# A hybrid attention and convolution layer on eight cores: the loads at the start paced by x, the rotary step rebuilt without GpSimd, a fifth convolution chunk moved beside q/k/v, and the order of the attention step changed

**Profile.** How to read it: one execution, slowest core, us unless ns; L and a number is a source line. 1 busy time by engine, 2 the same in 40 slices (tenths; PEclk the granted TensorE clock), 3 DMA queues, 4 the chain that set the end, 5 groups by cost and what they waited for, 6 DMA issues and landing times.

```text
span 966.7 us, 16322 instructions; the slowest of 8 cores (961.6 to 966.7 us)
## 1 busy us (share of the span) xinstructions
PE 802.8 (83%) x5112; PEld 411.9 (43%) x5112; DVE 528.8 (55%) x871; ACT 347.7 (36%) x735; POOL 145.8 (15%) x194
## 2 busy tenths in 40 slices
PE   0378899988888869877776777776999999999998
PEld 0333444443343334544444444434444444444443
DVE  1256467799999995356555555554322323233343
ACT  2577555545444444444433334342111111111000
POOL 3000034554554450000000000000000000000000
PEclk9988999999999979999998999986999999999999
DMA  8934060150050056019011000024502222110594
GB/s 161 233 116 136 12 86 10 17 84 1 1 89 1 0 84 104 12 24 163 2 23 23 6 1 1 2 34 109 93 13 38 44 44 45 23 22 1 207 311 156
DMA packets 24595, 61.22 MB, mean 63 GB/s; under 512 B 3968, under 2 KB 4864, under 8 KB 23808
## 3 DMA queue, kind: packets, MB, share of 16 engines
q0 software_dynamic: 12240, 26.40, 18.1%
q1 hardware_dynamic: 12272, 33.79, 11.6%
HBM read 77.00 MB, written 13.51 MB: 94 GB/s over the span
## 4 chain that ended last, share of the span: by engine, by line
PE 60%; DVE 17%; issue 11%; ACT 5%; DMA 4%; DVEq 1%; POOL 1%; SPq 0%; ACTq 0%; POOLq 0%
PE p_pair L556 25%; PE p_pair L428 10%; PE p_pair L492 8%; PE p_pair L569 6%; PE p_pair L444 6%; DMA s_xbuf<-xin 4%; DVE s_tC L874 3%; PE p_pair L521 2%; DVE s_qn L843 2%; DVE s_za L914 2%; DVE s_ssq L831 1%; PE p_pair L477 1%; DVE s_ybuf L811 1%; DVE s_qT L899 1%; DVE s_ybuf L772 1%
## 5 line engine op out<-in xcount | busy, mean ns | idle before, releaser
L428 PE MATMUL p_pair<-s_xnT,s_ring 128*128 128x512 bf16 (+2 forms) x1280 | 268.9, 363 | 35.7 <-ACT s_xnT L594 29.4
L428 PEld LDWEIGHTS p_pair<-s_xnT,s_ring 128*128 128x128 bf16 x1280 | 116.9, 103 | 146.9 <-issue 52.5
L556 PE MATMUL p_pair<-s_xnT,s_ring 128*128 128x512 bf16 (+1 forms) x640 | 132.8, 352 | 1.2 <-DVE s_qT L899 1.2
L492 PE MATMUL p_pair<-s_xnT,s_wza 128*128 128x256 bf16 (+1 forms) x576 | 77.7, 297 | 64.5 <-DVE s_za L914 61.5
L444 PE MATMUL p_pair<-s_wqkv,s_xnT 128*128 128x512 bf16 x416 | 99.3, 383 | 19.0 <-DVE s_qn L843 19.0
L492 PEld LDWEIGHTS p_pair<-s_xnT,s_wza 128*128 128x128 bf16 x576 | 57.0, 107 | 83.4 <-issue 72.6
L556 PEld LDWEIGHTS p_pair<-s_xnT,s_ring 128*128 128x128 bf16 x640 | 58.9, 99 | 62.5 <-issue 3.1
L1017 POOL TENSOR_TENSOR s_tS<-s_qn,s_tab 128x512 f32<-128x512 f32 (+1 forms) x52 | 66.7, 1282 | 114.7 <-DVE s_qn L843 114.7
L702 ACT ACTIVATE s_PT<-p_pair 128x1024 bf16<-128x1024 f32 x66 | 67.3, 1020 | 38.2 <-PE p_pair L477 36.6
L978 POOL DMA_DIRECT2D s_ring<-w_g x32 | 16.9, 528 | 392.6 <-PE p_pair L428 226.0
L948 DVE TENSOR_TENSOR s_m<-s_sgb,p_pair 128x512 f32<-128x512 f32 (+1 forms) x40 | 24.3, 608 | 88.8 <-PE p_pair L556 88.2
(11 more groups left out here) (98 smaller groups left out, 959.5 us busy)
## 6 DMA issues: line engine op xcount, KB each, us to landing
s_xbuf<-xin SPq DMA_DIRECT2D x18, 512.0 KB, 5.9
s_xo<-xin SPq DMA_DIRECT2D x17, 512.0 KB, 6.7
y<-s_xo SPq DMA_DIRECT2D x34, 256.0 KB, 3.7
s_ring<-w_b POOLq DMA_DIRECT2D x32, 256.0 KB, 6.0
s_ring<-w_g POOLq DMA_DIRECT2D x32, 256.0 KB, 4.5
s_wqkv<-w_qkv POOLq DMA_DIRECT2D x6, 512.0 KB, 29.5
s_wza<-w_za POOLq DMA_DIRECT2D x8, 256.0 KB, 5.9
s_wo<-w_o POOLq DMA_DIRECT2D x2, 1024.0 KB, 16.4
```

The costliest lines, as they stand in the source:

```text
L428: ins = e.matmul(o, lhsT=ring[ch % RING][:, kk, :], rhs=xnT[:, kk, c0:c0 + width], start=(kk == 0), stop=(kk == 7))
L492: ins = e.matmul(bank(ZA_BANK)[:, j * w:(j + 1) * w], lhsT=wza[j0 + j][:, k, :], rhs=xnT[:, k, c0:c0 + w], start=(k == 0), stop=(k == 7))
L556: ins = e.matmul(o, lhsT=ring[ch % RING][:, k, :], rhs=src[:, k, c0:c0 + w], start=(k == 0), stop=(k == 7))
```

**Old kernel.**

| | us |
|---|---|
| median of 3 runs (lowest to highest) | 967.76 (967.54 to 968.61) |
| the profiled execution, its time | 968.13 |
| its span on the slowest core | 966.7 |
| busy in it: TensorE / VectorE / ScalarE / GpSimd | 802.8 / 528.8 / 347.7 / 145.8 |

**Reference program.**

```python
def _rms_norm(x, w):
    xf = x.astype(jnp.float32)
    r = lax.rsqrt(jnp.mean(xf * xf, axis=-1, keepdims=True) + EPS)
    return (xf * r).astype(x.dtype) * w.astype(x.dtype)

def _rope(x, pos):
    ...
    return jnp.concatenate([x1 * cos - x2 * sin, x2 * cos + x1 * sin], axis=-1).astype(x.dtype)

def _causal_conv(u_ext, w):
    ...

def _layer(h, pos, valid, conv_prefix, attend, norm_w, w_in, q_norm_w, k_norm_w, sinks,
           conv_w, w_proj_a, w_proj_b, w_out):
    n, t, _ = h.shape
    xn = _rms_norm(h, norm_w)
    p = jnp.einsum('ntd,de->nte', xn, w_in)
    q, k, v, z_a, b, c, hc, z_b, g_a, g_b = jnp.split(p, _split_points(), axis=-1)
    q = _rope(_rms_norm(q.reshape(n, t, N_HEADS, HEAD_DIM), q_norm_w), pos)
    k = _rope(_rms_norm(k.reshape(n, t, N_KV_HEADS, HEAD_DIM), k_norm_w), pos)
    v = v.reshape(n, t, N_KV_HEADS, HEAD_DIM)
    o_a = attend(q, k, v, sinks)
    u = jnp.where(valid[None, :, None], c * hc, 0)
    u_ext = jnp.concatenate([conv_prefix.astype(u.dtype), u], axis=1)
    o_b = b * _causal_conv(u_ext, conv_w)
    br_a = jnp.einsum('nte,ed->ntd', o_a * jax.nn.silu(z_a), w_proj_a)
    br_b = jnp.einsum('nte,ed->ntd', o_b * jax.nn.silu(z_b), w_proj_b)
    mixed = jax.nn.sigmoid(g_a) * br_a + jax.nn.sigmoid(g_b) * br_b
    return h + jnp.einsum('ntd,de->nte', mixed, w_out), k, v, u_ext
```

**Patch.**

- Start: four of the first eight weight chunks wait until four x units are normed, and the q/k/v weights until 10 and 14 are. The first items run in the order (0,0), (0,1), (1,0), (1,1), and the x units of a tile are turned between the projections just ahead of that tile.
- Rotation: GpSimd no longer scales tables or multiplies. The tables are scaled once, in two wide VectorE operations. VectorE multiplies the projection, straight from PSUM, with the cosine and the sine table in one operation of 1,024 columns, adds the two products with the halves swapped, and then multiplies by the inverse norm.
- Convolution chunks 2 to 6 (before: 2 to 5) run beside q/k/v, and only chunk 7 beside attention. VectorE's part of an item is spread over the four events of the next one, and ScalarE's multiplication by the last tap comes after the first two operations of the z gate.
- Attention: in VectorE's program both score halves are masked in one operation, one step later; the gate fill is evicted in its own step instead of the next; and the transpose T follows S0 of two steps later.

The diff, cut to its core:

```diff
+Q_WEIGHT = {"kv": 1.0, "q0": 2.0, "q1": 2.0}
...
-PRE_J, Q_J = 2, 6
-ITEMS = ([(j, t) for t in range(5) for j in range(PRE_J)] + [(j, t) for j in range(PRE_J, 8) for t in range(5)])
+PRE_J, Q_J = 2, 7
+ITEMS = [(0, 0), (0, 1), (1, 0), (1, 1)] + [(j, t) for t in range(2, 5) for j in range(PRE_J)]
+ITEMS += [(j, t) for j in range(PRE_J, 8) for t in range(5)]
 ITEM = {jt: k for k, jt in enumerate(ITEMS)}
...
+Q_FULL_TILES = 4 * (Q_J - PRE_J) - 1.5
...
+    def steps():
+        for k in range(NB + 1):
+            for e in range(4 if k < NB else 3):
+                yield k, e
+    todo = steps()
     for ch in range(RING):
         plan.append(("W", ch))
+    after = {(0, e): 2 + e for e in range(4)}
+    for t in range(2, 5):
+        k = ITEM[1, t - 1]
+        for n, ke in enumerate(((k - 1, 3), (k, 0), (k, 1), (k, 2))):
+            after[ke] = 2 + 4 * (t - 1) + n
     add("X", 0)
     add("X", 1)
-    x = 2
-    for k in range(K_PRE):
-        for e in range(4):
-            conv(k, e)
-            if e % 2 and x < NX:
-                add("X", x)
-                x += 1
-                if x in (8, 10):
-                    add("L", "wq%d" % (x // 2 - 4))
+    for k, e in itertools.islice(todo, 4 * K_PRE):
+        conv(k, e)
+        if (k, e) in after:
+            x = after[k, e]
+            add("X", x)
+            if x in (10, 14):
+                add("L", "wq%d" % (x // 4 - 2))
     add("L", "masks")
     t, load, full = 0, 0.0, 0
-    weight = [1.7 if q[0] == "kv" else 2.75 for q in QITEMS] + [1.0] * QLAG
+    weight = [Q_WEIGHT[q[0]] for q in QITEMS] + [1.0] * QLAG
     total = sum(weight)
-    for k in range(K_PRE, K_Q):
-        for e in range(4):
-            conv(k, e)
-            full += 0.25 if ITEMS[k][1] else 0.05
-            while t < NQ + QLAG and load < total * full / Q_FULL_TILES:
-                add("Q", t)
-                load += weight[t]
-                if t == NX:
-                    add("L", "wq2")
-                elif t == NX + 18:
-                    add("L", "wza1")
-                elif t == NQ:
-                    add("L", "wza0")
-                elif t == NQ + QLAG - 1:
-                    add("L", "cache")
-                t += 1
-    k, e = K_Q, 0
+    for k, e in itertools.islice(todo, 4 * (K_Q - K_PRE)):
+        conv(k, e)
+        full += 0.25 if ITEMS[k][1] else 0.06
+        while t < NQ + QLAG and load < total * full / Q_FULL_TILES:
+            add("Q", t)
+            load += weight[t]
+            if t == NX:
+                add("L", "wq2")
+            elif t == NX + 18:
+                add("L", "wza1")
+            elif t == NQ:
+                add("L", "wza0")
+            elif t == NQ + QLAG - 1:
+                add("L", "cache")
+            t += 1
+    done, rest = 0.0, 4 * (NB - K_Q)
     for i in range(-LEAD, NS + 2):
         add("S0", i)
+        add("T", i - 2)
         add("F", i)
         add("S1", i)
+        if i < 0:
+            conv(*next(todo))
         add("PV", i - 1)
-        n = 0
-        while k < NB and n < 2:
-            conv(k, e)
-            n += 1 if ITEMS[k][1] == 0 else 2
-            k, e = (k, e + 1) if e < 3 else (k + 1, 0)
-        if k == NB and e < 4 and n == 0:
-            conv(NB, e)
-            e += 1
-        add("T", i - 1)
+        if i >= 0:
+            done += rest / (NS - 3)
+            while done >= 1:
+                done -= 1
+                for ke in itertools.islice(todo, 1):
+                    conv(*ke)
+    for ke in todo:
+        conv(*ke)
...
                         if t >= 3:
-                            e.wait_ge(s_qn, t - 2)
+                            e.wait_ge(s_rp, t - 2)
+                            e.wait_ge(s_ssum, t - 2)
                             e.wait_ge(s_v, min(t - 2, NX))
...
-                    e.wait_ge(s_msk, 2 * i + 2)
+                    e.wait_ge(s_msk, i + 1)
                     if i >= 1:
                         e.wait_ge(s_on, i)
...
-                    e.wait_ge(s_u, k + 1)
                     if k > 0:
                         e.wait_ge(s_ob, k)
-                    if k == K_Q:
-                        e.wait_ge(s_half, 1)
-                    if t == 0:
-                        e.activation(out=ybuf[:, 0:128].rearrange("p (s t) -> p s t", t=8), in_=us[j % 2][:, :, 2:10],
-                                     func=AF.Copy, scale=cw[:, j, 2:3]).then_inc(s_y0, 1)
-                        e.wait_ge(s_usin, j + 1)
-                        e.copy(out=cso[:, 16 * j:16 * j + 16, :], in_=us[j % 2][:, :, 8:10]).then_inc(s_cso, 1)
-                    else:
-                        u = ubuf[k % 3]
-                        e.activation(out=ybuf[:], in_=u[:, 2:514], func=AF.Copy, scale=cw[:, j, 2:3]).then_inc(s_y0, 1)
-                        if t == 4:
-                            e.copy(out=cpo[:, j, :], in_=u[:, 512:514]).then_inc(s_cpo, 1)
-                        else:
-                            if k >= 1:
-                                e.wait_ge(s_y2, k)
-                            e.copy(out=next_u(k)[:, 0:2], in_=u[:, 512:514]).then_inc(s_car, 1)
+                        if ITEMS[k - 1][1] in (1, 2, 3):
+                            e.wait_ge(s_y2, k)
+                            e.copy(out=next_u(k - 1)[:, 0:2], in_=ubuf[(k - 1) % 3][:, 512:514]).then_inc(s_car, 1)
...
                         e.wait_ge(s_e2, k + 1)
-                        e.activation(out=gbuf[:, 0:w], in_=gbuf[:, 0:w], func=AF.Exp, scale=-1.0).then_inc(s_sz, 1)
                     else:
                         e.activation(out=gbuf[:, 0:w], in_=z, func=AF.Tanh, scale=0.5).then_inc(s_sz, 1)
+                    e.wait_ge(s_u, k + 1)
+                    if k == K_Q:
+                        e.wait_ge(s_half, 1)
+                    if t == 0:
+                        e.activation(out=ybuf[:, 0:128].rearrange("p (s t) -> p s t", t=8), in_=us[j % 2][:, :, 2:10],
+                                     func=AF.Copy, scale=cw[:, j, 2:3]).then_inc(s_y0, 1)
+                    else:
+                        e.activation(out=ybuf[:], in_=ubuf[k % 3][:, 2:514], func=AF.Copy,
+                                     scale=cw[:, j, 2:3]).then_inc(s_y0, 1)
+                    if k < K_Q:
+                        e.activation(out=gbuf[:, 0:w], in_=gbuf[:, 0:w], func=AF.Exp, scale=-1.0).then_inc(s_sz, 1)
+                    if t == 0:
...
-            def mask_scores(i, kb):
+            def mask_scores(i):
...
+                p = PT[i % 2]
+                e.wait_ge(s_exp, 2 * i + 2)
+                if u == SAMPLE:
...
                 else:
-                    mi = 1 if kb == 1 else (2 if u == 0 else 0)
-                    v = p[:].rearrange("p g (a t) -> p (g a) t", t=128)
-                    ins = e.tensor_tensor(out=v, in0=v, in1=masks[:, mi, :].unsqueeze(1).broadcast_to([128, 8, 128]),
-                                          op=ALU.mult)
+                    mk = masks[:, 1:3, :][:, ::-1, :] if u == 0 else masks[:, 0:2, :]
+                    v = p[:].rearrange("p k g (a t) -> p k (g a) t", t=128)
+                    ins = e.tensor_tensor(out=v, in0=v, in1=mk.unsqueeze(2).broadcast_to([128, 2, 8, 128]), op=ALU.mult)
                 ins.then_inc(s_msk, 1)
...
+            def gate_attention(n):
+                u, gp = STEPS[n]
+                e.wait_ge(s_atr, n + 1)
...
+                else:
+                    half = u // 2
+                    e.wait_ge(s_zg, 2 + 4 * half + 4)
+                    zc = (u % 2) * 128
+                    e.tensor_tensor(out=qT[:, 4 * gp:4 * gp + 4, ucol(u)], in0=bank_bf(OT_BANK, 4),
+                                    in1=za[half % 2][:, 4 * gp:4 * gp + 4, zc:zc + 128], op=ALU.mult).then_inc(s_gate, 1)
+            def gate_tile(f):
+                e.wait_ge(s_th, f + 1)
...
+                e.scalar_tensor_tensor(out=dst, in0=th[:], scalar=1.0, in1=bank(ZA_BANK), op0=ALU.add,
+                                       op1=ALU.mult).then_inc(s_zg, 1)
...
+                elif ev[0] == "B":
+                    k, ty = ev[1], ev[2]
+                    if ty == 0 and k > 0:
...
+                        e.wait_ge(s_y1, k + 1)
+                        e.scalar_tensor_tensor(out=yv, in0=tap[0], scalar=taps_w(k)[:, ITEMS[k][0], 0:1], in1=yv,
+                                               op0=ALU.mult, op1=ALU.add).then_inc(s_y2, 1)
+                    elif ty == 1 and k > 0:
...
+                        e.wait_ge(s_b[3], k + 1)
+                        e.wait_ge(s_y2, k + 1)
+                        e.tensor_tensor(out=ybuf[:, 0:w], in0=ybuf[:, 0:w], in1=bank(conv_bank(k, 3))[:, 0:w],
+                                        op=ALU.mult).then_inc(s_y3, 1)
+                    elif ty == 2:
+                        if k > 0:
+                            gate_conv(k - 1)
+                        if k < NB:
+                            make_u(k)
+                    elif ty == 3:
+                        j, t = ITEMS[k]
...
```

(153 more changed lines are left out.)

192 lines of the change are left out of this document (59 added, 133 removed).

**Forecast.** TensorE was taken as nearest its limit (802.8 of 966.7 us), with a ring of waits pacing attention. Start -14, q/k/v +16 and attention -69 give -67, less some 7 of new waits: -60, so 908 us, 882 to 936 eight times in ten.

**Effect.** The edit saved 5.4% of the run time.

The changed kernel takes 916.69 us (914.19 to 917.58, 4 runs) against 968.18 us for the kernel before on the same chip; the ratio is 0.9462 [0.944, 0.9485], 52 us faster. The profiled execution has a span of 914.5 us on the slowest core, with TensorE busy for 789.6, VectorE 507.1, ScalarE 352.5 and GpSimd 45.3 us.

What follows compares the result with a forecast made beforehand.

Steps and rivals of the forecast that it cites:

- the fifth chunk in q/k/v: q/k/v stage: 16 more projections of 8 matmuls, 28 us of TensorE work, plus 2 for the chunk's small tile.
- attention: the order of the step: Attention: evicting the gate fill in its own step and taking masks off the path to PV cuts 7.7 us a step to 5.8.
- attention: the chunk that left: Attention: half of the 62.7 us of convolution matmuls leaves, 30 us of the 69 us gain.
- The start: Kernel start: with weights held back from the shared transfers, the first full tile starts 14 us sooner.
- The rotation on VectorE: q/k/v: wide product 1.25 us, q item 3.76 to about 3.3, 16 us less over 34; k/v items and tables return 10.
- The q/k/v stage: q/k/v with a fifth convolution chunk: TensorE at its limit, near 272 us, 16 us longer.
- The attention stage: Attention: near 210 us in place of 279, 69 less, of which 30 is moved work.
- The convolution's operations spread over the next item's events: VectorE's convolution work beside q/k/v and attention: the prediction gave this spread no term of its own.
- Some 7 us of new waits: Cache load before the first scores and x units packed more densely: some 7 us taken off the gain.
- The rival: Attention: single banks for scores, PV and fill hold 7.7 us a step, q/k/v grows by 30, 984 us; slower given 0.06.

**Why the prediction was right in its sum, and where its steps missed.**

The forecast was 908 us, in a range of 882 to 936; the kernel takes 916.7 us against 968.2 before. The main cause of the gain is one move in VectorE's program: the gate fill of an attention step is evicted in that step, and no longer in the next one behind the convolution's operations, a mask and the gate of an older step. Moved alone in the kernel before, it gave 906.9 us, 60 us less than before, and took the attention stage from 277.5 to 217.2 us. The fill has one PSUM bank, TensorE runs its program in order, and in the kernel before it stood 61.5 us in front of the next fill until that bank was free. Of the 60.3 us that the stage lost, 45.7 were idle time, and 14.6 were matmuls that ran at a mean granted clock of 0.96 in place of 0.91.

The sum came out by luck. Its large terms missed by 6 to 32 us each, and the misses cancel (the forecast's +16 for q/k/v is split into -14 and the chunk's +30, its -69 for attention into -39 and the chunk's -30):

| term, us | forecast | measured |
|---|---|---|
| start, to the first full tile | -14 | -13.2 |
| new waits (x units packed denser, cache load): the part with conv chunks 0 and 1 | +7 | +5.6 |
| q/k/v without a fifth chunk | -14 | -28.8 |
| the fifth chunk in q/k/v | +30 | +40.0 |
| attention: the order of the step | -39 | -64.0 |
| attention: the chunk that left | -30 | -23.8 |
| attention: the convolution's new plan | 0 | +31.9 |
| projections | 0 | +0.1 |
| sum | -60 | -52.2 |

The measured terms are differences of stages in one profile of each kernel. The order of the step is the kernel before with all three moves of it (213.5 against 277.5 us). The chunk is the changed kernel with four and with five chunks beside q/k/v (245.4 and 221.6). The convolution's plan (where VectorE's operations and TensorE's projections stand among the events) is what is left between 213.5 and 245.4 us, two stages with the same items and the same attention order; their kernels also differ in the loads and the rotation ahead of the stage, and no run moved the plan alone.

- **The start: 14 us sooner to the first full tile.** Right: 51.7 to 38.5 us, and without the pacing waits it was 51.4 again and the kernel 13 to 15 us slower. Only 7.6 us reached the first q/k/v projection, because the part between takes 84 us where it took 78.4. The forecast had allowed for x units packed more densely in its 7 us of new waits, and did not take them off here.
- **The rotation on VectorE: 1.25 us for the wide product, a q item from 3.76 to about 3.3.** Right: it took 1.22 us. The forecast counted 10 us of this as given back by the k/v items and the tables, and so a gain of 6 us. That was too small: the changed kernel with the old rotation took 935.9 us, 19 to 21 us more. Part of the difference are convolution operations that also became faster: the middle-tap operation took 881 ns in the kernel with GpSimd's arithmetic and 749 without it, the gate product 840 and 689.
- **The q/k/v stage: 16 us longer, to 272 us, with TensorE at its limit.** Measured 11.2, and that hides two misses that cancel. The forecast's sum does not come out either: its own terms (16 less, 10 given back, 30 more) add to 24, and TensorE's 226.5 busy us in the stage before plus 30 make 256. The fifth chunk was priced at 30 us and cost 40.0: with four chunks in the changed kernel that stage takes 228.8 us, with five 268.8. The rest of the change took 28.8 us out of the stage (257.6 to 228.8).
- **The attention stage: 69 us shorter, 30 of it moved work.** Measured 55.9. The order of the step was worth 64.0 us and not 39. The moved work was read as if work that leaves a stage shortens it by its own length: put back, the fifth chunk lengthened the stage by 23.8 us. With the old order of the convolution's operations a stage with all eight full items took 213.5 us, 8 less than the change with four. The steps have slack: in the kernel with only the fill moved TensorE was idle for 33.6 us of the stage, and waited 13.6 us at the transpose and 6.9 at the scores. The fifth chunk left this stage and went to one where TensorE was busy for 96% of the time: it costs the change 18 to 20 us (897.0 us without it).
- **The convolution's operations spread over the next item's events: put at nothing.** This is the step that failed most. With eight full items beside attention the stage takes 245.4 us with the new plan and 213.5 with the old one. TensorE's waits for the product with the b projection are 23.5 us in the one and 3.9 in the other. The new plan does that product at the event of the next item's second projection, in front of which TensorE waits for it; beside attention VectorE reaches it only behind a whole step. One event earlier in the changed kernel, the wait fell from 13.4 to 2.3 us and the time to 903.2 us, 13 us less.
- **Some 7 us of new waits, for the cache load and the x units.** The x units came, at 5.6 us; no wait for the cache load shows among TensorE's waits of the attention stage.
- **The rival, that single banks hold the step at 7.7 us (984 us).** Wrong: the change's steps take 5.4 us with the same banks. When an eviction is programmed decided the time, not how many banks there are.

The Trainium skill, in Perfetto Trace Analysis, Optimization Strategy, advises to find the gaps on the engine that matters, to see which semaphore ends them, and then to make that dependency start sooner. The trace agrees: one such gap, 61.5 us in 30 waits on one releaser, was worth 60 us once its dependency started sooner. The same section takes the same gap repeating over a stretch for a sign that there may be too few buffers; here the same single bank did without the gap once its reader came earlier.

**What to carry to other kernels.**

When a bank has one buffer, look at where in the reader's in-order program the operation stands that frees it: evict in the step that fills, ahead of what can wait. Before moving work from one stage to another, compare TensorE's busy share in both; here a chunk cost 24 us in the stage with waits and 40 in the stage at 96%. When operations are spread over events, check for each whether the event's own matmul waits for it; if it does, it stands one event too late.

**What the runs showed of the hardware.**

A VectorE operation with two SBUF operands that starts while GpSimd does arithmetic ends late, in these traces about 0.55 us after GpSimd's instruction does where it has 512 columns. VectorE and GpSimd in the kernel before (start us, us, engine, line, what):

```profile
211.95 0.68 DVE L864 TENSOR_TENSOR s_qb<-s_tC,s_tS 128x512 bf16<-128x512 f32 x1
212.30 1.46 POOL L1017 TENSOR_TENSOR s_tS<-s_qn,s_tab 128x512 f32<-128x512 f32 x1 [3.94 <-DVE s_qn L843]
212.55 1.75 DVE L874 TENSOR_TENSOR s_tC<-s_qn,s_tab 128x512 f32<-128x512 f32 x1
213.72 0.90 POOL L1007 TENSOR_TENSOR s_tab<-s_rot,s_wqk 128x128 f32<-128x128 f32 x1
```

The sum (L864) began before GpSimd's product and took 0.68 us. The product (L874) began 0.25 us behind it and ended 0.54 us after it, and 33 of the 34 products of q items did so within 0.02 us. Their 1,724 ns are therefore some 0.68 of work and the rest a wait for GpSimd. It goes the other way too: GpSimd's table operation, 0.47 us beside an operation of VectorE that reads PSUM, took 0.90 when it began during the product. Operations that read a PSUM bank did not grow: the product with the b projection took 0.67 to 0.69 us in all ten cases in which it began during a GpSimd operation. The Trainium skill, in SBUF — State Buffer, SBUF: two separate sides, says that VectorE and GpSimd share a pair of ports that one instruction holds whole, and that an operation of VectorE with two SBUF inputs contends for it with a GpSimd operation that reads SBUF. The traces agree in which operations grew and, nearly always, in that the one that started first was not slowed; in one case at 200.39 us VectorE's had started 0.08 us before GpSimd's and still took 1.11 us in place of 0.75.

The same attention matmuls took more busy time at a lower granted clock. With the convolution's new plan the stage with eight full items had a mean clock of 0.90 and TensorE was busy for 194.4 us; with the old plan (the kernel before with the new attention order), and otherwise the same work in that stage, it was:

```profile
387.30:600.80 213.50, 180.85 (x1870) 112.14 (x1869) 152.81 (x274) 105.61 (x151) 5.29 (x10) 0.96 0.20 34
```

That is 0.96 and 180.9 us, and 1,870 matmuls against 1,869. So 13.6 of the 31.9 us between these two stages is TensorE's own busy time, and the other 18.3 is idle time, which the 19.6 us more of waits for the product with the b projection cover. Together with the fill moved alone (0.91 to 0.96, 14.6 us) this is a second pair in which the stage with fewer waits had the higher clock. In both pairs the waits cost busy time besides their own length; what brings the clock down was not tested.
